# One transformer layer on eight cores: key and value sums taken by quarters, context loaded early, the last modulation chunk in four pieces

**Trace summary.** How to read it: one execution, slowest core, us unless ns; L and a number is a source line. 1 busy time by engine, 2 the same in 40 slices (tenths; PEclk the granted TensorE clock), 3 DMA queues, 4 the chain that set the end, 5 groups by cost and what they waited for, 6 DMA issues and landing times.

```text
span 1514.3 us, 19786 instructions; the slowest of 8 cores (1502.5 to 1514.3 us)
## 1 busy us (share of the span) xinstructions
PE 1356.9 (90%) x7289; PEld 660.1 (44%) x7430; DVE 666.4 (44%) x1215; ACT 341.8 (23%) x603; POOL 50.2 (3%) x94
## 2 busy tenths in 40 slices
PE   0343889999898999999999999999999999999995
PEld 0121455566444444444444444444444444444442
DVE  0010567788577567662344222443222333112677
ACT  0000256656553005521000111000111000111232
POOL 2010100000000000000000000000000000000000
PEclk9855899999999999999999999999999999999998
DMA  9999998667668994489542432523424425339312
GB/s 180 202 200 204 212 167 146 111 119 133 126 133 161 247 163 84 98 139 173 99 90 56 90 78 56 111 57 70 98 56 84 83 56 104 63 64 157 115 77 91
DMA packets 22687, 179.93 MB, mean 119 GB/s; under 512 B 3200, under 2 KB 7552, under 8 KB 11968
## 3 DMA queue, kind: packets, MB, share of 16 engines
q0 software_dynamic: 15328, 155.42, 55.8%
q1 hardware_dynamic: 7264, 23.23, 4.4%
HBM read 311.26 MB, written 8.39 MB: 211 GB/s over the span
## 4 chain that ended last, share of the span: by engine, by line
PE 75%; DMA 12%; DVE 4%; issue 4%; ACT 3%; another core or an unknown queue 2%; POOL 0%; DVEq 0%; ACTq 0%; SPq 0%; POOLq 0%
PE psd L340 31%; PE ps L340 30%; PE ps L483 6%; DMA regW<-w_in 3%; DMA regW<-w_ada 3%; DMA regW<-w_ff 2%; DMA regA<-x_tm 2%; PE ps L348 2%; DMA regB<-ctxT 2%; ACT regD L329 1%; PE ps L443 1%; DVE regD L625 1%; PE ps L666 1%; ACT regC L329 1%
## 5 line engine op out<-in xcount | busy, mean ns | idle before, releaser
L340 PE MATMUL ps<-regC,regW 128*128 128x512 bf16 (+1 forms) x1048 | 234.4, 378 | 6.0 <-ACT regC L329 3.3
L340 PE MATMUL psd<-regC,regW 128*128 128x512 bf16 x1052 | 237.0, 379 | 1.0
L329 ACT ACTIVATE regD<-ps 128x512 f32<-128x512 f32 (+1 forms) x91 | 57.0, 626 | 521.3 <-PE ps L340 511.4
L340 PEld LDWEIGHTS ps<-regC,regW 128*128 128x128 bf16 x1072 | 104.7, 98 | 130.6 <-issue 8.4
L340 PEld LDWEIGHTS psd<-regC,regW 128*128 128x128 bf16 x1072 | 104.6, 98 | 127.6 <-issue 1.6
L969 DVE TENSOR_TENSOR regW<-regD 128x512 bf16<-128x512 f32 x64 | 44.3, 693 | 179.7 <-ACT regD L329 179.7
L340 PE MATMUL ps<-regW 128*128 128x512 bf16 x504 | 120.2, 379 | 0.4
L340 PE MATMUL ps<-regW,regB 128*128 128x512 bf16 x502 | 120.1, 379 | 0.5
L340 PE MATMUL psd<-regW,regB 128*128 128x512 bf16 x439 | 104.9, 379 | 2.1 <-DMA regW<-w_ff 1.6
L340 PE MATMUL psd<-regW 128*128 128x512 bf16 x437 | 104.8, 379 | 0.6
L969 DVE TENSOR_TENSOR regB<-regD 128x512 bf16<-128x512 f32 x48 | 33.2, 693 | 132.5 <-ACT regD L329 132.5
(11 more groups left out here) (157 smaller groups left out, 1477.8 us busy)
## 6 DMA issues: line engine op xcount, KB each, us to landing
regW<-w_ff POOLq DMA_DIRECT2D x31, 2048.0 KB, 14.3
regW<-w_ada POOLq DMA_DIRECT2D x24, 2048.0 KB, 25.5
regW<-w_in POOLq DMA_DIRECT2D x7, 2048.0 KB, 18.9
regA<-x_tm SPq DMA_DIRECT2D x8, 1024.0 KB, 27.7
regW<-w_out POOLq DMA_DIRECT2D x4, 2048.0 KB, 18.5
regC<-xT POOLq DMA_DIRECT2D x12, 640.0 KB, 34.7
y<-regA SPq DMA_DIRECT2D x7, 1024.0 KB, 4.0
regB<-xT POOLq DMA_DIRECT2D x4, 640.0 KB, 42.5
```

The costliest lines, as they stand in the source:

```text
L329: return e.activation(out=out_ap, in_=in_ap, func=func, **kw)
L340: ins = te.matmul(ps_ap, lhsT=l, rhs=r, start=(i == 0), stop=(i == n - 1))
```

**Old kernel.**

| | before |
|---|---|
| time, median of 3 runs (lowest to highest) | 1521.34 us (1520.41 to 1590.14) |
| the profiled execution's own time | 1515.89 us |
| its span on the slowest core | 1514.3 us |
| TensorE matmul busy | 1356.9 us, 90% of the span |
| VectorE, ScalarE busy | 666.4 us (44%), 341.8 us (23%) |
| chain that ended last, by engine | PE 75%, DMA 12%, DVE 4%, issue 4%, ACT 3% |
| longest wait by kind of PE up to 250 us | 81.9 us in 8 waits, for w_ada loads |

**Reference program.**

```python
mod = adaln(c, w_ada[l], b_ada[l])[:, :, None, :]               # silu(c) @ w_ada + b_ada, six parts of 2048
mod_c = adaln(c_ctx[None, :], w_ada[l], b_ada[l])[:, :, None, :]
h_ctx = modulate(ctx, mod_c[:, 0], mod_c[:, 1])                 # x * (1 + scale) + shift
k_ctx, v_ctx = context_kv(h_ctx, w_in[l])
h = modulate(x, mod[:, 0], mod[:, 1])
mix = latent_mixer(h, k_ctx, v_ctx, rope, w_in[l], ...)         # q, k, v, u, g = h @ w_in; rope on q and k;
                                                                # windowed attention + context keys + sink; gMLP gate; @ w_out
x = layer_norm(ALPHA * x + mod[:, 2] * mix, ln1_g[l], ln1_b[l])
ff = squared_relu_mlp(modulate(x, mod[:, 3], mod[:, 4]), w_ff1[l], w_ff2[l])
x = layer_norm(ALPHA * x + mod[:, 5] * ff, ln2_g[l], ln2_b[l])
```

**Change tried.** The key and value sums of the last four token tiles are formed by quarters too, in one PSUM bank, and gathered in float32 in SBUF (KVS); after the last quarter each lacks one quarter of the depth and one addition on VectorE. The last w_ada chunk of the first stage comes in four DMAs of a quarter each, and between their matmuls TensorE runs matmuls on old tiles whose result nobody reads (warm). The context goes to bytes that are free from the start (CT), its load is issued ahead of the rope tables and of the first query weights, and its modulation stands ahead of the key transposes on ScalarE. The context's matmuls stand among the key tiles, the copy of V moves from VectorE to ScalarE, and the gate's bias products (bb_half) move into the u projection. The w_ada chunks of the attention's time change places (12 to 14 in the q projection, 8 to 11 in the u projection), one later chunk is requested a step earlier, and the order of PSUM banks in the output projection changes. The diff, cut where lines only move:

```diff
--- before.py
+++ after.py
@@ -247,7 +247,6 @@
         XTR = [mk("XTR%d" % i, "C" if i < 6 else "B", (i % 6) * 5120, F32, [NH * 128]) for i in range(8)]
         HCT = [mk("HCT%d" % k, "C", k * 512, BF16, [CTX]) for k in range(16)]
         LB = mk("LB", "C", 30720, BF16, [16, 32])
-        CTXT = mk("CTXT", "B", 0, F32, [16, CTX])
         CAT = [[mk("CAT%d_%d" % (k, t), "C", k * 2048 + t * 256, BF16, [128]) for t in range(NT)] for k in range(16)]
         H2T = [[mk("H2T%d_%d" % (k, t), "C", k * 2048 + t * 256, BF16, [128]) for t in range(NT)] for k in range(16)]
         CATall = mk("CATall", "C", 0, BF16, [16, TOK]); P.regions["C"].remove(CATall)
@@ -284,6 +283,11 @@
         OB = [dmk("OB%d" % i, BF16, [256]) for i in range(2)]
         ZB = [mk("ZB%d" % i, "B", 8192 + i * 4096, BF16, [2048]) for i in range(2)] + [mk("ZB%d" % (2 + i), "D", PM[0].lo + i * 4096, BF16, [2048]) for i in range(2)]
         assert PM[0].lo + 8192 <= OB[1].hi
+        KVS = [mk("KVS%d" % t, "D", PM[0].lo + t * 2048, F32, [512]) for t in range(4)]
+        assert PM[0].lo + 8192 <= OB[1].hi
+        CT = [mk("CT%d" % k, "D", GATE[0].lo + k * 1024, F32, [CTX]) for k in range(8)]
+        CT += [mk("CT%d" % (8 + k), "B", 10240 + k * 1024, F32, [CTX]) for k in range(6)]
+        CT += [mk("CT%d" % (14 + k), "A", 51200 + k * 1024, F32, [CTX]) for k in range(2)]
         JUNK = mk("JUNK", "D", PM[0].lo, BF16, [2048])
         IDB = dmk("IDB", BF16, [128])
         ONESB = dmk("ONESB", BF16, [128])
@@ -431,6 +435,29 @@
             while ada_pend:
                 ada_stage2(ada_pend.pop(0), pb2)
 
+        def warm(n):
+            pb = PSB[6]
+            mm_group(pb.ap, [(HT[0].ap[:, 0:128], HT[j % 4].ap[:, 0:512]) for j in range(n)], HT[0:4], [pb])
+
+        def ada_pieces(n, pb):
+            allowed = [q for q in wslots[0] if q not in wpinned]
+            s = min(allowed, key=lambda q: P.region_last_use("W%d" % q))
+            for i in range(4):
+                wp = mk("WP%d_%d" % (n, i), "W%d" % s, i * 4096, BF16, [4, 512])
+                dma("gpsimd", wp.ap, w_ada[n][:, i * 2048:(i + 1) * 2048].rearrange("p (k n) -> p k n", k=4), "wp%d" % i, "slot", writes=[wp])
+
+                def fni(te, i=i, wp=wp):
+                    ins = None
+                    for g in range(4):
+                        ins = te.matmul(pb.ap[32 * g:32 * g + 32, :], lhsT=LB.ap[:, 4 * i + g, :], rhs=wp.ap[:, g, :],
+                                        start=(i == 0), stop=(i == 3), tile_position=(0, 32 * g))
+                    return ins
+                P.add("tensor", fni, [LB, wp], [pb])
+                warm(8 if i < 3 else 3)
+            vec(lambda e: e.tensor_copy(out=MT.ap, in_=pb.ap), [pb], [MT])
+            ada_stage2(n, pb)
+            warm(7)
+
         def ada_chunk(n, pb=None):
             W = wload("ada", n)
             lhs = LB if n < 8 else LF
@@ -439,7 +466,7 @@
                 ins = None
                 for i in range(4):
                     for g in range(4):
-                        k = 4 * g + i
+                        k = 4 * i + g
                         ins = te.matmul(pb.ap[32 * g:32 * g + 32, :], lhsT=lhs.ap[:, k, :], rhs=W.ap[:, k, :],
                                         start=(i == 0), stop=(i == 3), tile_position=(0, 32 * g))
                 return ins
@@ -485,7 +512,7 @@
             return P.add("tensor", fn, reads, [ps])
 
         NKP = 6
-        use_banks([6, 7])
+        use_banks([7])
         Wkv = None
         vec(lambda e: e.tensor_scalar(out=BADAT.ap[:, 16:32], in0=BADAT.ap[:, 16:32], scalar1=1.0, scalar2=None, op0=ALU.add), [BADAT], [BADAT])
         for q in range(4):
@@ -493,8 +520,11 @@
                 load_x(k)
             ada_chunk(4 + q)
             ada_flush()
-            ada_chunk(q)
-            ada_flush()
+            if q == 3:
+                ada_pieces(q, PSB[7])
+            else:
+                ada_chunk(q)
+                ada_flush()
             for k in range(4 * q, 4 * q + 4):
                 xs = XTR[k % 8]
                 if k % 2 == 0:
@@ -510,28 +540,49 @@
                 for t in range(NKP):
                     mm_part(PSB[t].ap, [(HT[k].ap[:, t * 128:(t + 1) * 128], Wkv.ap[:, k, :]) for k in ks],
                             [Wkv] + [HT[k] for k in ks], PSB[t], q == 0, ks[-1] == 15)
+            for t in range(NKP, NH):
+                if q == 3:
+                    break
+                pb, kvs = PSB[6], KVS[t - NKP]
+                mm_part(pb.ap, [(HT[k].ap[:, t * 128:(t + 1) * 128], Wkv.ap[:, k, :]) for k in range(4 * q, 4 * q + 4)],
+                        [Wkv] + HT[4 * q:4 * q + 4], pb, True, True)
+                if q == 0:
+                    act(kvs.ap, pb.ap, AF.Copy, [pb], [kvs])
+                else:
+                    vec(lambda e, kvs=kvs, pb=pb: e.tensor_tensor(out=kvs.ap, in0=pb.ap, in1=kvs.ap, op=ALU.add), [pb, kvs], [kvs])
+        for k0, k1 in ((0, 8), (8, 14), (14, 16)):
+            c0 = CT[k0]
+            dst = tiles[c0.region][:, c0.lo // 4:c0.lo // 4 + (k1 - k0) * CTX].rearrange("p (k t) -> p k t", t=CTX)
+            dma("gpsimd", dst, ctxT[k0 * 128:k1 * 128, :].rearrange("(k p) t -> p k t", p=128), "ctx%d" % k0, "slot", writes=CT[k0:k1])
         cload(ROPEC, ropeC.rearrange("(t p) d -> p t d", p=128), "gpsimd", grp="r")
         cload(ROPES, ropeS.rearrange("(t p) d -> p t d", p=128), "gpsimd", grp="r")
         Wq0 = wload("win", 0)
-        dma("gpsimd", CTXT.ap, ctxT.rearrange("(k p) t -> p k t", p=128), "ctx", "slot", writes=[CTXT])
         cload(WST, w_sT.rearrange("p (a b) -> p a b", a=8), "gpsimd", grp="s")
         cload(NEG, masks.rearrange("p (a b c) -> p a b c", a=3, b=2), "gpsimd", grp="n")
         cload(BB, b_s.partition_broadcast(128), "gpsimd", grp="bb")
         cload(SELB, selb, grp="b", after=[HT[14]])
         cload(LN1GT, ln1_gT, grp="b")
         cload(LN1BT, ln1_bT, grp="b")
+        for k in range(16):
+            act(HCT[k].ap, CT[k].ap, AF.Identity, [CT[k], MODCOL[0], MODCOL[1]], [HCT[k]],
+                bias=MODCOL[0].ap[:, k, 1:2], scale=MODCOL[1].ap[:, k, 1:2])
         gate_bias(2)
 
         kv_bank = {t: PSB[t] for t in range(NKP)}
 
         def kv_mm(t, pb):
             kv_bank[t] = pb
-            mm_group(pb.ap, [(HT[k].ap[:, t * 128:(t + 1) * 128], Wkv.ap[:, k, :]) for k in range(16)], [Wkv] + HT, [pb])
+            mm_part(pb.ap, [(HT[k].ap[:, t * 128:(t + 1) * 128], Wkv.ap[:, k, :]) for k in range(12, 16)],
+                    [Wkv] + HT[12:16], pb, True, True)
 
         def kv_evac(t):
             pb = kv_bank[t]
-            rope(pb, 0, 2, t, KR[t % 3])
-            vec(lambda e: e.tensor_copy(out=Vb[t].ap, in_=pb.ap[:, 256:512]), [pb], [Vb[t]])
+            src = pb
+            if t >= NKP:
+                src = KVS[t - NKP]
+                vec(lambda e: e.tensor_tensor(out=src.ap, in0=pb.ap, in1=src.ap, op=ALU.add), [pb, src], [src])
+            rope(src, 0, 2, t, KR[t % 3])
+            act(Vb[t].ap, src.ap[:, 256:512], AF.Copy, [src], [Vb[t]])
 
         def kv_tr(t):
             pt_ = kv_bank[t]
@@ -540,39 +591,8 @@
             transposes([(ptb[:, h * 128:(h + 1) * 128], qr.ap[:, h * 128:(h + 1) * 128]) for h in range(2)], [qr], [pt_])
             act(KTall.ap[:, :, t * 128:(t + 1) * 128], ptb[:, 0:256].rearrange("p (h q) -> p h q", h=2), AF.Copy, [pt_], KT)
 
-        kv_mm(6, PSB[6])
...
-        for k in range(16):
-            act(HCT[k].ap, CTXT.ap[:, k, :], AF.Identity, [CTXT, MODCOL[0], MODCOL[1]], [HCT[k]],
-                bias=MODCOL[0].ap[:, k, 1:2], scale=MODCOL[1].ap[:, k, 1:2])
-
         def q_mm(W, t, pb):
             mm_group(pb.ap, [(HT[k].ap[:, (t + 1) * 128:(t + 2) * 128], W.ap[:, k, :]) for k in range(16)], [W] + HT, [pb])
-
...
@@ -581,23 +601,47 @@
         def ctx_v(tb, pb):
             mm_group(pb.ap[:, 0:256], [(HCT[k].ap[:, tb * 128:(tb + 1) * 128], Wkv.ap[:, k, 256:512]) for k in range(16)], [Wkv] + HCT, [pb])
             act(VC.ap[:, tb, :], pb.ap[:, 0:256], AF.Copy, [pb], [VC])
...
+        kv_mm(6, PSB[6])
+        kv_evac(0)
+        kv_mm(7, PSB[7])
+        kv_evac(1)
+        kv_tr(0)
+        kv_evac(2)
+        kv_tr(1)
+        kv_mm(8, PSB[0])
+        kv_evac(3)
+        kv_tr(2)
+        kv_mm(9, PSB[1])
+        kv_evac(4)
+        kv_tr(3)
+        ctx_k(0, PSB[2])
+        kv_evac(5)
+        kv_tr(4)
+        ctx_k(1, PSB[3])
+        kv_evac(6)
+        kv_tr(5)
+        ctx_v(0, PSB[4])
+        kv_evac(7)
+        kv_tr(6)
+        ctx_v(1, PSB[5])
+        wfree(Wkv)
+        q_mm(Wq0, 0, PSB[2])
+        kv_evac(8)
+        kv_tr(7)
+        rope(PSB[2], 0, 4, 1, QR[0])
+        q_mm(Wq0, 1, PSB[3])
+        kv_evac(9)
         kv_tr(8)
-        ctx_k(1, PSB[5])
+        rope(PSB[3], 0, 4, 2, QR[1])
         kv_tr(9)
-        bb_half(0)
-        bb_half(1)
-        ctx_v(0, PSB[6])
-        ctx_v(1, PSB[7])
-        wfree(Wkv)
```

(23 more changed lines are left out.)

**Effect.** The kernel now needs 0.57% less time.

| | before | after |
|---|---|---|
| time, median of 6 runs each, taken in turns | 1520.88 us | 1508.97 us |
| ratio, after to before, with 95% interval | | 0.9943 (0.9919 to 0.9968) |
| the profiled execution's own time | 1515.89 us | 1506.74 us |
| its span on the slowest core | 1514.3 us (core 4) | 1505.2 us (core 7) |

The change makes the kernel faster by 0.57%, some 9 us. Executions in which the cores of one die ran at a visibly lower clock are left out of every ratio, but not out of the two medians, which therefore lie further apart than the ratio says. The same kernel, measured once more beside the kernel before, gave 0.9951 (0.9933 to 0.9968).

What follows compares the result with a forecast made beforehand. The prediction took the kernel as DMA-bound up to about 153 us, then held by the context until the scores. A 14 us gain less 2 to 3 us back, net 11 to 12, gave 1510 us, range 1501 to 1519.

Steps and rivals of the forecast that it cites:

- this path: Before the first scores: context load issued at 161.72 us, landing at 184.5, then modulation, matmuls and transposes set the end.
- the gain at the scores: First attention scores were to start at 189 to 190 us instead of 203.62, a gain of 14 us.
- the loss in the attention: Gate's bias moved into the busier attention, with less evenly starting steps behind, was to give back 2 to 3 us.
- The last w_ada data: End of the DMA-bound stretch: same bytes moved, so this data should still land near 153 us.
- VectorE's chain: Work over ten key and two query tiles before the scores: start near 165.5 us, some 23 us long.
- the 7 us: Estimated delay of the rope tables, queued behind the context's 2 MB, ahead of VectorE's start.
- the 14 us: Claimed gain at the first attention scores, from 203.62 us to 189 to 190.
- The quarter sums: Key and value products 6 to 9: only a quarter left at the end, 3.5 us in place of 14.
- The moved bias and the uneven steps: Gate's bias, 3.54 us, returns within the attention and later steps start less evenly: 2 to 3 us back.
- The feared other side: Delayed rope tables and query weights hold VectorE and TensorE 12 us, later loads and bias cost 4: 1525 us.

Runs made afterwards that it cites:

- sums whole: The changed kernel with the last four key tiles multiplied over the whole depth after the last quarter, no float32 gathering; ratio to before 0.9969.
- chunk whole: The changed kernel with the last w_ada chunk of the first stage in one load and no matmuls on old tiles; ratio to before 0.9936.
- pieces alone: The changed kernel with the four pieces of the last w_ada chunk kept but without the 34 matmuls on old tiles; ratio to before 0.9940.

**Why the prediction was right.**

The main cause of the gain is the context's early load with its earlier place in the order. With the context part alone put back (load, buffer, modulation and products as before, everything else changed) the kernel was as slow as before, ratio 1.0007 (0.9990 to 1.0024), and the first attention scores started at 200.05 us in the mean of the cores, against 200.55 before and 192.07 after the change. The prediction had named this path: the context landing at 184.5 us, its modulation, and its products in front of the scores. The run does not separate the early load from the earlier place of the work on it.

The path was right, the closeness of the time is in part luck. The prediction said 1510 us by a net gain of 11 to 12 us; the median is 1508.97 us, but by the ratio the gain is 8.7 us (0.57% of 1521). Of its terms, the gain at the scores was too high by 5.5 us and the loss in the attention too low by about 2 us, and a gain of 4.0 us that it did not have filled part of the hole.

- The last w_ada data were to land near 153 us as before, and TensorE was to save some 4 us ahead of VectorE's chain. The data did land by then, but TensorE came late: it reached the last piece at 153.7 to 159.2 us, where before the change it had started on the whole chunk when that landed, at 149.4 to 153.3. The quarter sums that take turns in one bank and the 34 matmuls on old tiles stood in front of it. Without these matmuls, or with the chunk in one load, the kernel was no slower (0.9940 and 0.9936 of before), so the pieces and the matmuls between them bought nothing that these runs can see.
- VectorE's chain was to start near 165.5 us: the tables queued behind the context, 7 us by an estimate for which it names no row, against the 4 us that TensorE saves. It started at 165.95 in the mean. On four of eight cores the trace names the rope tables as what it waited for, on the other four TensorE, so the number is right and the reason half of it. Behind the context the tables landed at 165.4 us in the mean of the cores; with the context put back they landed at 158.8, so the 7 us were about right (5 to 7 us over six executions). The chain then started at 161.42, so at VectorE the place in the queue costs 2 to 4.5 us. On this the Trainium skill, page "DMA: Bandwidth & Descriptors", section "Two DMAs through the same engine are not ordered", says that within one queue of one DMA engine descriptors start in order. The trace agrees: on the slowest core the second table was issued at 117.2 us, 3.4 us behind the context's first part, and landed behind all of the context, at 167.7.
- VectorE's chain was to take 23 us, with scores at 189 to 190, a gain of 14 us. From the first rope to the first scores it took 26.1 us (192.07 - 165.95): at the query tiles VectorE waits for TensorE, 1.94 us at one place on the slowest core, because the context's products now stand in front of the query products. And the 14 us were counted from 203.62, the latest core; the mean before was 200.55. The gain there was 8.5 us. This is the term that was mis-sized most.
- The quarter sums were to leave 3.5 us of products in place of 14. With the sums whole the first scores came at 194.46, against 191.20 and 192.07 in two executions of the changed kernel, and the time was 0.9969 (0.9956 to 0.9982) of before. So the sums are worth 2 to 3 us at the scores, not the 10 us of TensorE's time that they save: part of that time lay under the wait for the rope tables.
- The moved bias and the uneven steps were to give 2 to 3 us back. The attention gave back 4.4 us (194.7 us in place of 190.4 between first and last scores), of which 3.2 us are two waits of TensorE for the bank that the bias uses.
- A gain of 4.0 us behind the attention was not in the prediction at all. By the traces it comes from the chunk of w_ada that is requested one step earlier, which the prediction did not mention. TensorE no longer waits 4.28 us for the copy of that chunk's products, as it did on every core, and 2.6 of the 4.0 us are gained by the first product of the output projection. The earlier chunk also lets a w_out load go out 7.0 us ahead of the loads of the input tiles in place of 3.1, and VectorE's wait for the first late tile falls from 6.5 to 4.0 us in the mean of the cores. Putting the bank order back did not undo the gain (265.5 us for the stretch in place of 264.9, 269.0 before); the earlier request was not run alone. About the shared engines the Trainium skill, page "DMA: Bandwidth & Descriptors", section "Queues, rings and completion order", says that each takes packets in turn from the queues that have work. The trace fits that so far as the input tiles, on another queue, took 32.3 us until VectorE's use in the mean of the cores when the weight load was issued closer to them, and 28.9 us after.

The feared other side, 1525 us by rope tables and query weights holding the engines 12 us longer, did not come: the rope tables landed 5 to 7 us later and held VectorE 2 to 4.5 us.

**What to carry to other kernels.**

When a load lies on the path, look first at what its buffer waits for: here 2 MB of context waited for the bytes of input tiles. Loading it early into free bytes, with the work on it moved forward, made the whole gain. What then goes first on the same queue delays what stands behind it, so count the next load in the queue into the sum. Work that fills an idle engine can make it late for the data: here it was still busy when the data lay ready, and the kernel was no faster for it. A stretch's gain is to be taken over all cores, not from the slowest alone, and when a stretch grows shorter, all of its waits are to be compared before one of them is called the cause.

**What the runs showed of the hardware that was not expected.**

Raising TensorE's clock while it waits for data brought no gain that these runs can see. With the matmuls on old tiles the granted clock from 140 to 160 us was 0.66 to 0.91 over the eight cores, without them 0.54 to 0.64 (chunk whole) and 0.57 to 0.71 (pieces alone), and the last piece's products took 0.40 us on core 7 with them and 0.62 on core 6 without. Still the kernels without them took 0.9936 and 0.9940 of the time before, the one with them 0.9943 and, run again, 0.9951.

A load's time to land went with a few microseconds of lead of another queue's load. From the first of five issues of input tiles to VectorE's use of the tile that it waited for it took 32.3 us in the mean of the cores (33.5 on core 1, 493.51 - 459.97) when a 2 MB weight load had gone out 3.1 us ahead. It took 28.9 us (27.3 on core 1, 483.65 - 456.32) when that load had gone out 7.0 us ahead, and 28.5 us with the same lead and the old bank order. No run changed the lead alone.

Two small loads behind 2 MB on the same queue landed 5 to 7 us later, at 163.5 to 165.4 us in place of 158.8, but held the engine that needed them only 2 to 4.5 us, because with the context late that engine started at 161.42, and on seven of the eight cores it waited there for TensorE and not for the tables.
